# Moving the W_o step of a hybrid decoder layer into the next slot, with the biased scores in SBUF

### Which function is being tuned?

```python
def decoder_layer(x, k_buf, v_buf, pool_buf, conv_buf, lw):
    h = rms_norm(x, g_pre_mix)
    q, k, v, u = mixer_projection(h, w_in, b_in)      # 8 q heads x 64, 2 kv heads x 64, 512 pooling channels
    ...
    attn = window_attention_prompt(q, k, v, sinks, slopes)   # window 128, ALiBi, sink logits
    pool = multiscale_pool(u, 0, w_pool, pool_scale)         # trailing means over 2, 4, 8, 16
    mix = jnp.concatenate([rms_norm(attn, g_attn_out), rms_norm(pool, g_pool_out)], axis=-1) @ w_o
    x = x + rms_norm(mix, g_post_mix)
    up = rms_norm(x, g_pre_ffn) @ w_up
    ...
    x = x + rms_norm(conv_ffn(up_ext, conv_w, conv_b, w_down), g_post_ffn)
```

### What was edited?

Seven things move together. (1) VectorE writes the biased scores to two SBUF buffers `S`, one for each head group, and ScalarE takes the exponential from there; qk waits for the scores in place of the exponentials. (2) The transposes of mix_in and the copy to mixT of a block stand in the next slot, and W_o follows them there behind qk. (3) The two squares of the W_o output are one instruction over both banks. (4) z_out and the residual add stand a slot later. (5) One values product is taken in each slot (bank 5), four blocks ahead, and the ring of values has 8 buffers instead of 12. (6) The projections are dealt out anew. (7) VectorE's copy of the transposed probabilities stands ahead of the second score, and pv goes to bank 0. The same reordering is made in the last four slots.

```diff
@@ -311,7 +311,7 @@
             t.qT = [sb(s1, "qT0", [128, 4, 512], BF16), qT1]
             t.kT = ring(s1, "kT", [128, 640], BF16, 2)
             t.dd = ring(s1, "dd", [128, 4, 512], BF16, 2)
-            t.v = ring(s1, "v", [128, 128], BF16, 12)
+            t.v = ring(s1, "v", [128, 128], BF16, 8)
             dd1 = t.dd[1][:].rearrange("p g n -> p (g n)").bitcast(F32)
             t.kv_out = dd1[:, 512:768]
             t.nm = ring(s1, "nm", [128, 8], F32, 2)
@@ -324,7 +324,8 @@
             t.attn = ring(s1, "attn_sb", [128, 512], F32, 2)
             t.mix_in = ring(s1, "mix_in", [128, D], BF16, 2)
             t.mixT = sb(s1, "mixT", [128, 8, 128], BF16)
-            t.sq_out = sb(s1, "sq_out", [128, 512], BF16)
+            t.S = ring(s1, "S", [128, 2, 256], F32, 2)
+            t.sq_out = sb(s1, "sq_out", [128, D], BF16)
             t.k0m = sb(s1, "k0m", [128, 16], BF16)
             t.k0f = sb(s1, "k0f", [128, 16], F32)
@@ -428,15 +429,16 @@
 NSLOT = len(ORD)
 FIRST_CHUNKS = ("k", "q0", "q1", "u3", "u2", "q2", "q3", "u1", "u0")
 FIRST_BANKS = (3, 4, 1, 6, 7, 2, 5)
-CHUNKS = ('k', 'q0', 'q1', 'u3', 'u2', 'u1', 'u0', 'q2', 'q3')
-
-PARTS = ((('k',), ('q0',), ('q1',), ()), (('u3',), ('u2',), ('u1',), ()), (('u0',), ('v1',), ('q2',), ()), (('q3',), ('v2', 'v3'), ('v4',), ()))
+CHUNKS = ('k', 'q0', 'q1', 'u3', 'u2', 'q2', 'u1', 'q3', 'u0')
+
+PARTS = (('k', 'q0', 'q1'), ('u3', 'u2', None), ('q2', 'u1', None), ('q3', 'u0', None))
 GROUP_ORDER = (3, 2, 1, 0)
 TRB, PTB, PVB = 0, 5, 6
 QKB = (3, 4)
 RING = (1, 2, 7)
 WOB = (1, 2)
-PARTB = (7, 5, 7, 7)
+PARTB = (7, 5, 7)
+VALB = 5
 def x_rows(t, a):
@@ -477,13 +479,13 @@
 def pv_bank(p):
-    return PTB if p < LATE else TRB if p == NSLOT - 1 else late_bank(p, 3)
+    return late_bank(p, 3) if LATE <= p < NSLOT - 1 else TRB
 def pt_bank(p, half):
     if p == NSLOT - 1:
         return (TRB, PTB)[half]
-    return (PTB, TRB)[half] if p < LATE else late_bank(p, 2 * half)
+    return (PTB, TRB)[half] if p < LATE else late_bank(p, half)
 LATE = 29
@@ -507,7 +509,7 @@
 def up_bank(k, hv):
     if k < NHELD:
         n = 2 * k + hv
-        return late_bank(LATE + n // 4, (1, 4, 5, 6)[n % 4])
+        return late_bank(LATE + n // 4, (2, 4, 5, 6)[n % 4])
     if k < NEARLY:
         return LAST_UPB[(2 * k + hv) % 4]
     if k == NEARLY:
@@ -585,11 +587,6 @@
                        op=ALU.mult).then_inc(s.a_mul, 1)
-def v_column(B):
-
-    return 128 if B > 4 and (B - 1) % 4 == 2 else 0
-
-
 def next_super(p):
     B = ORD[p]
@@ -630,7 +627,13 @@
 def parts_of(p):
     sn, bi = next_super(p)
-    return (sn, ((), (), (), ())) if sn is None else (sn, PARTS[bi])
+    return (sn, (None, None, None)) if sn is None else (sn, PARTS[bi])
+
+
+def values_of_slot(p):
+
+    B = ORD[p]
+    return B + 4 if 0 < B <= 28 else None
 def mix_pe(pe, t, s, st):
@@ -657,19 +660,13 @@
             ins = pe.matmul(out=bank(t, bk), lhsT=t.W_in[:, c, c0:c0 + 128], rhs=t.xT[sn % 2][:, c, :], start=(c == 0), stop=(c == 7))
         ins.then_inc(s.g_mm, 1)
-    def values(B, bk=None):
+    def values(B, bk):
         sn, bi = super_of(B), (B - 1) % 4
         pe.wait_ge(s.a_xT, B + 1)
-        if bi == 2 and B > 4:
-            st.ring[("v", B)] = bk
-            claim(bk, s.v_sb, B)
-        else:
-            bk, before = ring_bank(st, ("v", B), s.v_sb, B) if bk is None else take_bank(st, ("v", B), bk, *((s.kv_rows, 2) if B == 32 else (s.v_sb, B)))
-            wait_bank(before)
+        wait_bank(take_bank(st, ("v", B), bk, *((s.kv_rows, 2) if B == 32 else (s.v_sb, B)))[1])
         c0, c1 = (512, 768) if B == 32 else (640, 768)
-        v0 = v_column(B)
         for c in range(8):
-            ins = pe.matmul(out=bank(t, bk)[:, v0:v0 + c1 - c0], lhsT=t.xT[sn % 2][:, c, bi * 128:(bi + 1) * 128], rhs=t.W_in[:, c, c0:c1],
+            ins = pe.matmul(out=bank(t, bk)[:, 0:c1 - c0], lhsT=t.xT[sn % 2][:, c, bi * 128:(bi + 1) * 128], rhs=t.W_in[:, c, c0:c1],
                             start=(c == 0), stop=(c == 7))
         ins.then_inc(s.v_mm, 1)
@@ -684,7 +681,7 @@
         if B == 0:
             pe.wait_ge(s.q0z, 2)
         for g in range(2):
-            wait_bank(claim(QKB[g], s.probs, 8 * p + 4 * half + 2 * g + 2))
+            wait_bank(claim(QKB[g], s.scores, 4 * p + 2 * half + g + 1))
         for i in range(2):
             for g in range(2):
                 gs = slice(64 * g, 64 * g + 64)
@@ -718,7 +715,7 @@
             for n in range(4):
                 h = heads(half, n // 2)[n % 2]
                 for kb in (1,) if B == 0 else (0, 1):
-                    v = t.v0 if B == 0 or B + kb == 1 else t.v[(B - 1 + kb) % 12]
+                    v = t.v0 if B == 0 or B + kb == 1 else t.v[(B - 1 + kb) % 8]
                     ins = pe.matmul(out=bank(t, pv_bank(p))[:, h * 64:(h + 1) * 64], lhsT=t.PT[half][:, 2 * n + kb, :],
                                     rhs=v[:, (h // 4) * 64:(h // 4 + 1) * 64], start=(kb == 0 or B == 0), stop=(kb == 1))
         ins.then_inc(s.pv, 1)
@@ -879,69 +876,67 @@
     qk(1, 0)
     for p in range(NSLOT):
         sn, parts = parts_of(p)
+        units = early_units(p)
         def part(i):
-            for x in parts[i]:
-                if x[0] == "v":
-                    values(4 * (sn - 1) + int(x[1]), PARTB[i])
-                else:
-                    project(sn, x, PARTB[i])
-
-        units = early_units(p)
+            if parts[i] is not None:
+                project(sn, parts[i], PARTB[i])
         def up_of(i):
-            if units:
-                up_unit(pe, t, s, st, *units[i])
+            up_unit(pe, t, s, st, *units[i])
         if p < LATE:
             pt(p, 0)
             pt(p, 1)
             part(0)
             if p > 0:
-                wo(p - 1, 0)
+                e_tr(p - 1)
             pv(p)
+            part(1)
             sample(p)
             qk(p + 1, 1)
+            if p > 0:
+                wo(p - 1, 0)
             sample(p, 4)
             pool_mm(p)
             sample(p, 8)
             if p > 0:
                 wo(p - 1, 1)
             sample(p, 12)
-            part(1)
+            if values_of_slot(p) is not None:
+                values(values_of_slot(p), VALB)
             if norm_of_slot(p) is not None:
                 a_tr(norm_of_slot(p))
             part(2)
             qk(p + 2, 0)
-            e_tr(p)
-            part(3)
         elif p < NSLOT - 1:
             if p == LATE:
                 pe.wait_ge(s.a_xT, 37)
             pt(p, 0)
+            pt(p, 1)
             up_of(0)
-            pt(p, 1)
+            e_tr(p - 1)
+            pv(p)
+            up_of(1)
+            qk(p + 1, 1)
             wo(p - 1, 0)
             sample(p)
-            pv(p)
+            up_of(2)
+            pool_mm(p)
+            up_of(3)
             wo(p - 1, 1)
-            qk(p + 1, 1)
-            pool_mm(p)
-            up_of(1)
-            up_of(2)
-            up_of(3)
-            e_tr(p)
             if p + 2 < NSLOT:
                 qk(p + 2, 0)
         else:
             pt(p, 0)
+            pt(p, 1)
             up_of(0)
-            pt(p, 1)
+            e_tr(p - 1)
+            pv(p)
+            up_of(1)
             wo(p - 1, 0)
-            pv(p)
+            pool_mm(p)
             wo(p - 1, 1)
-            pool_mm(p)
-            up_of(1)
             up_of(2)
             e_tr(p)
             wo(p, 0)
@@ -990,7 +985,7 @@
                     act.wait_ge(s.pt_tr, 2 * (p - 1) + half + 1)
                 if p == 0 and j == 0 and i == 0:
                     act.wait_ge(s.p_zero, half + 1)
-                act.activation(out=t.P[half][:, n, k0:256], in_=bank(t, QKB[j])[:, i * 256 + k0:(i + 1) * 256], func=AF.Exp,
+                act.activation(out=t.P[half][:, n, k0:256], in_=t.S[j][:, i, k0:256], func=AF.Exp,
                                bias=t.nm[p % 2][:, h:h + 1], scale=-1.0, accum_out=t.den[p % 2][:, h:h + 1]).then_inc(s.probs, 1)
     def sink_exp(p):
@@ -1022,12 +1017,13 @@
         act.activation(out=t.mix_in[p % 2][:, 512:1024], in_=bank(t, PVB), func=AF.Copy,
                        scale=t.stat[2 + p % 2][:, 3:4]).then_inc(s.mix_p, 1)
-    def g_sq(p, half):
-        if p > 0 or half > 0:
-            act.wait_ge(s.g_sq, 2 * p + half)
-        act.wait_ge(s.wo_mm, 2 * p + half + 1)
-        act.activation(out=t.sq_out[:], in_=bank(t, st.ring[("wo", p, half)]), func=AF.Square,
-                       accum_out=t.ssq[4 + p % 2][:, half:half + 1]).then_inc(s.g_sq, 1)
+    def g_sq(p):
+        if p > 0:
+            act.wait_ge(s.g_sq, p)
+        act.wait_ge(s.wo_mm, 2 * p + 2)
+        b = wo_bank(p, 0)
+        act.activation(out=t.sq_out[:].rearrange("p (a b) -> p a b", a=2), in_=t.ps[:, b:b + 2, :], func=AF.Square,
+                       accum_out=t.ssq[4 + p % 2][:, 0:1]).then_inc(s.g_sq, 1)
     def sample(p):
         k = p - 2
@@ -1103,41 +1099,33 @@
     a_sq(9)
     for p in range(NSLOT):
         sn, parts = parts_of(p)
+        units = early_units(p)
```

(202 more changed lines are left out.)

### Where does the old version spend its time?

One profiled execution on the slowest core, in us unless ns is written; L12 is line 12 of the kernel. 1 busy time (PEld: TensorE's weight loads), 2 busy tenths in 40 slices (PEclk: granted clock), 3 DMA queues, 4 the chain that ended last, 5 costly groups with the idle time before them and its releaser, 6 DMA issues.

```text
span 1453.6 us, 27930 instructions; the slowest of 8 cores (1446.6 to 1453.6 us)
## 1 busy us (share of the span) xinstructions
PE 1347.1 (93%) x8407; PEld 688.5 (47%) x8554; DVE 961.2 (66%) x2067; ACT 796.6 (55%) x1784; POOL 522.3 (36%) x628
## 2 busy tenths in 40 slices
PE   4789897988988989999999999999999999999997
PEld 2445564554544434444444454454454454444454
DVE  3677667777778868277467558648738837846871
ACT  3678676877776655156346335435526616634631
POOL 1543434545545353133223223313313413423321
PEclk9999899999999999999999999999999999999999
DMA  9745444576757599710310220120031040023004
GB/s 268 243 111 132 98 110 116 127 158 156 154 121 133 116 202 174 165 17 1 88 19 11 58 44 15 40 63 15 30 73 16 15 88 15 1 63 47 4 7 68
DMA packets 51089, 122.87 MB, mean 85 GB/s; under 512 B 13969, under 2 KB 23407, under 8 KB 50880
## 3 DMA queue, kind: packets, MB, share of 16 engines
q0 software_dynamic: 21040, 51.29, 22.6%
q1 hardware_dynamic: 29336, 69.66, 15.2%
q10 hardware_dynamic: 568, 0.14, 0.0%
HBM read 104.00 MB, written 37.33 MB: 97 GB/s over the span
## 4 chain that ended last, share of the span: by engine, by line
PE 75%; issue 7%; DVE 7%; ACT 5%; DMA 3%; POOL 2%; DVEq 0%; SPq 0%; ACTq 0%; POOLq 0%
PE ps L538 39%; PE ps L1997 20%; PE ps L657 4%; PE ps L757 4%; ACT P L993 2%; DVE ps L1244 2%; DMA v_prompt<-dd 1%; ACT sq_out L1029 1%; DMA W_up<-w_in 1%; PE ps L847 1%; PE ps L704 1%; PE ps L1976 1%; PE ps L696 1%; PE ps L2011 1%; DVE z L1314 1%
## 5 line engine op out<-in xcount | busy, mean ns | idle before, releaser
L2159 DVE SCALAR_TENSOR_TENSOR act_out<-ps,cwb,act_out 128x510 f32<-128x510 f32 x672 | 461.0, 743 | 157.2 <-ACT act_out L549 155.1
L549 ACT ACTIVATE act_out<-ps,cwb 128x510 f32<-128x510 f32 x352 | 273.5, 777 | 295.6 <-PE ps L538 287.8
L584 POOL TENSOR_TENSOR act_out<-act_out 128x510 bf16<-128x510 f32 x176 | 225.7, 1284 | 418.6 <-ACT act_out L556 418.6
L538 PE MATMUL ps<-xT,W_up 128*128 128x512 bf16 x1500 | 332.1, 380 | 6.6 <-DVE act_out L567 3.1
L1997 PE MATMUL ps<-W_dn,act_out 128*128 128x512 bf16 (+1 forms) x1384 | 307.4, 379 | 1.3
L538 PEld LDWEIGHTS ps<-xT,W_up 128*128 128x128 bf16 x1536 | 150.0, 98 | 184.7 <-issue 6.8
L1997 PEld LDWEIGHTS ps<-W_dn,act_out 128*128 128x128 bf16 (+1 forms) x1408 | 149.6, 107 | 146.2 <-issue 1.3
L1606 POOL TENSOR_TENSOR stat<-stat,mhalf 128x1 f32<-128x1 f32 (+1 forms) x103 | 63.3, 615 | 231.4 <-DVE stat L417 230.9
L993 ACT ACTIVATE P<-ps,nm 128x256 bf16<-128x256 f32 (+2 forms) x264 | 120.6, 477 | 41.2 <-DVE nm L1244 41.0
L538 PE MATMUL ps<-xT,W_in 128*128 128x512 bf16 x624 | 138.6, 379 | 0.8
L538 PE MATMUL ps<-xT,up_pool 128*128 128x512 bf16 x624 | 138.6, 379 | 0.8
(11 more groups left out here) (221 smaller groups left out, 1516.4 us busy)
## 6 DMA issues: line engine op xcount, KB each, us to landing
z<-xp POOLq DMA_DIRECT2D x32, 512.0 KB, 5.9
y_prompt<-z SPq DMA_DIRECT2D x32, 512.0 KB, 3.2
act_out<-xp SPq DMA_DIRECT2D x31, 512.0 KB, 4.4
x_in<-y_prompt SPq DMA_DIRECT2D x28, 512.0 KB, 3.7
y_prompt<-z POOLq DMA_DIRECT2D x24, 512.0 KB, 5.5
W_up<-w_up POOLq DMA_DIRECT2D x16, 384.0 KB, 5.6
W_dn<-w_down POOLq DMA_DIRECT2D x2, 2816.0 KB, 39.6
W_up<-w_in SPq DMA_DIRECT2D x8, 640.0 KB, 15.0
```

The lines of the kernel that those rows point to most:

```text
L538: ins = pe.matmul(out=bank(t, bk), lhsT=up_weights(t, hv, j, c), rhs=t.x1nT[:, c, :], start=(c == 0), stop=(c == 7))
L549: act.activation(out=cc_of(t, k, hv)[:, 0:WOUT], in_=bank(t, up_bank(k, hv))[:, 2:512], func=AF.Identity, bias=t.cwb[:, ch, 3:4], scale=t. ...
L584: pool.tensor_tensor(out=t.a_sb[:, j, 0:WOUT], in0=cc_of(t, k, 0)[:, 0:WOUT], in1=cc_of(t, k, 1)[:, 0:WOUT], op=ALU.mult).then_inc(s.a_mul, 1)
L2159: dve.scalar_tensor_tensor(out=c, in0=bank(t, up_bank(k, hv))[:, i:i + WOUT], scalar=t.cwb[:, hv * NJ + j, i:i + 1], in1=c, op0=ALU.mult, ...
```

### What were the times without the change?

| what | value |
|---|---|
| time, median of 3 runs | 1456.5 us (lowest 1453.54) |
| profiled execution | 1454.81 us, its span 1453.6 us |
| spans of the 8 cores | 1446.6 to 1453.6 us |
| TensorE busy over the span | 1347.1 us (93%) |
| VectorE, ScalarE, GpSimd busy | 961.2, 796.6, 522.3 us |
| TensorE in the 400 us from 100 to 500 us | 351.5 us busy |
| TensorE in the 750 us from 700 to 1450 us | 738.7 us busy |
| granted TensorE clock of the cores | 0.983 to 0.986 |

### Did it help?

Faster: a run takes 2.4% less time than it did.

The kernel after the change takes 1420.56 us (median; lowest 1419.78), against 1456.76 us before. The ratio is 0.9756, with a 95% interval of 0.9737 to 0.9775, so it is faster by about 36 us. In some executions, whatever the kernel, cores of one die show a lower granted clock and take longer (one of 1581.77 us here, at 0.86 to 0.88); the ratios and comparisons leave those out.

The account below looks back on a forecast made before the run. It took TensorE as nearly the limit, with gain only from its idle time in the mixer: 33.3 us of waits less 15 to 18 given back, about 16 us less, so 1440 us, range 1424 to 1460.

Parts of the forecast that it names:

- The step that the qk waits of 17.6 us nearly go because the scores are in SBUF: Mixer slots: qk waited 17.6 us for exponentials to leave its banks; with SBUF scores VectorE frees them, nearly ending this.
- The step that the waits on mix_in, mixT and the copied probabilities go too, 33.3 us with those of qk: Mixer slots: TensorE's waits of 5.4 us (mix_in), 4.3 (mixT) and 6.0 (pv's copy) go; 33.3 us at stake with qk.
- The step that the xT copy, behind g_mean, and z give back 15 to 18 us: Mixer: xT copy behind g_mean waits about half a microsecond a slot, some 15 us over 29 slots; W_o awaits z.
- The step that put the clock at zero and took the whole effect from TensorE's idle time: Mixer: gain comes only from the few us TensorE idles in each 50; the stretch at clock 0.90 counts zero.
- The step that nothing is to be had behind the mixer: Behind the mixer: TensorE is nearly full and the code untouched, so no effect there.
- The strongest way to the other side, a new bank cycle of 1.5 us in each of 29 slots: Mixer: xT copy behind g_mean, z behind attn cost 43 us against 33, about 1466 us; slower by over 2%: 0.05.

### Why was the prediction right in direction and wrong in size?

The prediction said 1440 us, 1424 to 1460; the kernel takes 1420.56 us, so about twice the forecast gain of 16 us came; more than 2% had been given a chance of 0.13. On one core looked at closely (core 3), over the mixer's slots, the idle time of TensorE fell by 24.1 us where a net of 16 was forecast, and its busy time, put at nothing, fell by 15.4 us. That the 33 us of waits said to be at stake are close to the 36 us gained is luck.

**The main cause.** The change makes the mixer's slot shorter (12.7 to 13.7 us before, 11.4 to 12.6 us after, in the 13 middle slots of core 3, at clock 1.00) because two moves work as a pair. The transposes of mix_in (the input of W_o) stand a slot later, so TensorE no longer waits at the end of a slot for attn (VectorE's division of the values product pv), the squares, the rstd and mix_in; and a projection of 1.9 us stands between pv and qk (the raw scores), so that attn and z (VectorE's scaling of the W_o output, which frees the W_o banks) run under it. With the transposes alone put back the kernel took 1462.93 us in its fastest execution, 0.5% above before (38.6 us of waits on mix_in in 22 slots). With that projection alone moved away it took 1467.47 us, 0.8% slower than before. With the deferral alone, on the other side, the kernel before became 0.2% slower, and with VectorE's new order added 0.3%. Neither half brings anything without the other. That the two alone would give the gain is not shown: every run that had both also had the even spread of the values and ScalarE's new order.

**The step that the qk waits of 17.6 us nearly go because the scores are in SBUF.** They went, but not for that reason. With the scores put back in PSUM and all else kept, the kernel took 1419.89 us, the same, and qk waited 1.3 us for exponentials in all: in the new order the exponentials end more than a microsecond before qk needs the bank (at 289.3 and 294.3 us against 290.6 and 295.6). With only the scores moved to SBUF, qk's waits fell from 17.6 to 1.5 us, the wait on mix_in rose from 5.4 to 19.2, and the kernel took 1463 and 1464 us, against 1454 to 1457 us of before. A wait row tells where a loop is felt, not what each wait is worth when taken away alone.

**The step that the waits on mix_in, mixT and the copied probabilities go too, 33.3 us with those of qk.** Right as a sum: on core 3, over the same slots, these four kinds of waits were 31.3 us before and 1.0 us after, up to the last slot's pv.

**The step that the xT copy, behind g_mean, and z give back 15 to 18 us.** This term was too large. The mechanism is there (TensorE waits mostly 0.56 us at the second set of probability transposes, in 17 of the slots), but it is 10.7 us in all, and 8.8 us of waits on the xT copy were there before. The estimate counted the wait as if none had been. The net growth on core 3, with 2.5 us for z and 2.1 us for VectorE's copy of the values, is 6.5 us.

**The step that put the clock at zero and took the whole effect from TensorE's idle time.** This is the step that failed most. Of the 39.5 us that core 3 gained in the slots only 24.1 us was idle time of TensorE; 15.4 us was in its busy time, for two reasons.

The first is the clock. In the eight slots that hold most of the decode rows' work the granted clock was 0.91 before and 1.00 after, and the busy time fell from 103.01 to 94.82 us for the same matmuls. One of these slots took 21.7 us at clock 0.69 before and 14.9 us at 1.00 after. The clock hangs on both moves too: with the transposes put back, and with the projection moved away, the busy time over the slots was 360.9 and 362.1 us, at clocks of 0.97 and 0.98, against 350.7 us at 1.00.

The second is the overlap of matmuls. In the 13 middle slots, where the clock was 1.00 in both, the busy time still fell from 150.55 to 145.95 us: 27 waits fewer, 0.17 us each. A wait costs its idle time and also the overlap of the last matmul's end with the next one's start, which the profile counts as busy. After a wait-free pv of 0.63 us the next matmul starts 0.46 us behind its start, 0.17 us before its end. The ends of matmuls in a profile are modelled, so how the 17.6 us of this stretch divide into 13.0 idle and 4.6 busy is the profile's account; the 17.6 us are measured. The Trainium skill, "TensorE: Matmul & The Clock Gate", section "Step-by-step: what each phase is for", says that in a stream the drain of one matmul overlaps the fill of the next, and that an isolated one cannot hide it; the section "Single matmul latency" puts the part of a lone matmul's latency that does not depend on its columns at 166 ns at full clock. The 0.17 us here agrees, as far as modelled ends can tell. The Trainium skill, "Trainium Kernel Development and Optimization", section "Performance Expectations", calls matmul busy time a bad metric of distance to the roofline "because matmuls are pipelined"; the 4.6 us fewer busy for the same matmuls at the same clock agree.

**The step that nothing is to be had behind the mixer.** From the first whole FFN tile to the end core 3 took 915.1 us before and 914.2 us after: right.

**The strongest way to the other side, a new bank cycle of 1.5 us in each of 29 slots.** It did not come in this order, but its part with z behind attn is real: the run without the projection between pv and qk waited 21.1 us for z at W_o, in 13 slots. There the wait on the xT copy was 1.7 us.

**What the prediction did not see.** At the last slot's pv the lead was 43.0 us, and 35.8 us at the first whole FFN tile. The residual add, a slot later, had slipped behind 2.5 MB of weight loads in GpSimd's DMA queue, and the last z waited up to 8.5 us for the store behind that add. With add, small stores and loads issued in that order the kernel took 1414.61 us. From the last pv to that FFN tile this brought back 5.8 of the 7.2 us. With the add ahead of the loads but the small stores behind them it took 1423 us; then GpSimd waited 6.4 us for one of the stores.

The sum on core 3: 24.1 idle, 15.4 busy, 3.5 already ahead of the first slot, less 7.2 between the last pv and the first whole FFN tile, makes 35.8 us; its span fell by 36.8 us. The even spread of the values, the smaller ring and the single square were not tried apart.

### What carries over to other kernels?

Read a dense stage as a loop: ask which chain returns to TensorE within one slot, and for every product moved, which work of other engines then runs under which matmuls; take away one wait of a loop alone and it turns up at the next. When estimating from waits, count the net against the waits already there, and add the overlap lost at each wait and what a lowered clock costs in its stretches. When a step is put off by a slot, follow its DMAs too: it may cross a large load in the queue.

### What did the runs show of the hardware that was not expected?

- A wait of TensorE that vanished gave back 0.17 us beside its idle time, as busy time of the profile (4.6 us for 27 waits at clock 1.00).
- In the eight slots with most of the decode rows' work the granted clock was 0.91 before on the three cores looked at, and 0.97 to 1.00 after; on core 3 TensorE was busy 89% of them before and 93% after. In before the clock fell to 0.50, the lower level of 1.2 GHz, about 149 us into the span of core 3, amid 24 matmuls of 8 columns with only small products between them, and the next eight matmuls of 512 columns took 3.57 us there against 1.89 us elsewhere; it was back at 1.00 at 163 us, behind a projection. In after a projection and half of W_o (1.9 us each) stand ahead of and among the same matmuls, and on the three cores looked at the clock stayed at 1.00 in that slot. The Trainium skill, "TensorE: Matmul & The Clock Gate", section "What's actually happening", says that the default is throttled and activity releases it; the trace agrees in direction.
- DMAs issued by GpSimd waited for those issued ahead of them: a store of v_prompt of 64 KB issued behind 2.5 MB of loads kept GpSimd waiting 6.4 us, and with the store ahead of the loads that wait was gone. The Trainium skill, "DMA: Bandwidth & Descriptors", section "Two DMAs through the same engine are not ordered", says that within one queue of an engine the descriptors start in order, which agrees with these waits.
- Reading the scores from PSUM or from SBUF made no difference to this kernel's time (1419.89 and 1420.56 us).
